# The down-projection of a hybrid decoder block: split fp32 weights in 512-column streams against plain fp32 in 64-column strips

### What does this kernel compute?

```
h2 = rmsnorm(x, norm_ffn)
up = causal_dwconv(h2 @ w_up, conv_w, conv_b)      # 1024 -> 2 x 2816, width 3
gate, val = split(up, 2)
x = x + (silu(gate) * val) @ w_down                # 2816 -> 1024
return rmsnorm(x, norm_final)
```

### What was edited?

Down-projection with the roles as in the rest of the kernel. Each down unit is used as it was loaded, in plain fp32, as the stationary operand. For each of its 8 blocks of 128 output features there are two matmuls with 64 stationary columns each (`COLS`), whose outputs are partitions 0 to 63 and 64 to 127 of the block's quarter of bank 4 or 5. The moving operand is the gated product of the 64 tokens, kept whole (`gg`, [128, 22, 64]). The sum over the 22 units stays in PSUM, with features on partitions.

So these go: `down_hi`, `down_rest`, the rings `dh` and `wr`, the two split products of VectorE, `dsum` and the fold. The 32 KB per partition of `dh` become 8 more weight slots, 23 in all, free from M7 on. The sum of squares no longer uses VectorE's reduce: 16 matmuls with ones (64 columns each) add up the 8 blocks of `sq2` in PSUM.

```
-DRING = 8
-DN_POOL = [k for k in range(UPC) if k < DRING or k % 3 == 1]
+DN_BANK = 4
+COLS = [slice(64 * i, 64 * i + 64) for i in range(2)]
...
-        gg, ggs = put("gg", [P, 2, OWN]), put("ggs", [P, UPC, 2, OWN], F32R)
+        gg = put("gg", [P, UPC, OWN])
...
-        spans += [(X + 4 * K * i, free3) for i in range(DRING, (H_END - X) // (4 * K))]
+        spans += [(X + 4 * K * i, free3) for i in range((H_END - X) // (4 * K))]
...
-                for k in {7: [0, 1], 8: [2, 3, 4], 9: [5, 6, 7]}.get(b, []):
-                    down_hi(k)
-            for k in range(DRING, UPC):
-                down_hi(k)
-            a.wait_ge(dn_mm, 1)
-            A.activation(dsum[:, 0], psum(5), ACT.Copy).then_inc(dsum_ok, 1)
...
-                low = rests[place[INDEX[f"DN{k}"]][0]]
-                pe.wait_ge(*((d_lo_g, DN_POOL.index(k) + 1) if k in DN_POOL else
-                             (d_lo_v, 1 + sum(i not in DN_POOL for i in range(k)))))
+                w = unit(f"DN{k}")
                 if k % 2 == 0:
                     pe.wait_ge(gg_ok, k // 2 + 1)
-                for h in range(2):
-                    cols = slice(512 * h, 512 * h + 512)
-                    for part, w in enumerate((dh[:, k % DRING], low)):
-                        ins = M.matmul(psum(5 + h), ggs[:, k].rearrange("p a b -> p (a b)"), w[:, cols],
-                                       start=(k == 0 and part == 0), stop=(k == UPC - 1 and part == 1))
-                    if k == UPC - 1:
+                for o in range(KT):
+                    for cols in COLS:
+                        ins = M.matmul(quarter(DN_BANK + o // 4, o % 4)[cols, 0:OWN], w[:, o, cols], gg[:, k],
+                                       start=(k == 0 and o % 4 == 0), stop=(k == UPC - 1), skip_group_check=True)
+                    if k == UPC - 1 and o % 4 == 3:
                         ins.then_inc(dn_mm, 1)
...
-            for h in range(2):
-                pe.wait_ge(dsum_ok, h + 1)
-                for o in range(4):
-                    ins = M.matmul(quarter(3 + h, o)[:, 0:OWN], dsum[:, h, P * o:P * o + P], c("fold"),
-                                   start=True, stop=True)
-                ins.then_inc(fold_mm, 1)
-            pe.wait_ge(acc2_ok, 2)
-            M.matmul(psum(7)[:, 0:OWN], ones[:], acc2[:, 1, 0:OWN], start=True, stop=True).then_inc(ss2_mm, 1)
+            for o in range(KT):
+                if o % 4 == 0:
+                    pe.wait_ge(fsq_ok, o // 4 + 1)
+                for cols in COLS:
+                    ins = M.matmul(psum(7)[cols, 0:OWN], ones[:, cols], sq2[:, o, 0:OWN],
+                                   start=(o == 0), stop=(o == KT - 1))
+            ins.then_inc(ss2_mm, 1)
...
             def gated(b):
                 v.wait_ge(sl_ok, b + 1)
-                own.inc(V.tensor_tensor(gg[:], sl[:, b % 2], cv[:, b % 2, 1:4:2], ALU.mult))
-                hi, rest = (ggs[:, 2 * b:2 * b + 2, i] for i in range(2))
-                tt(hi, sl[:, b % 2], cv[:, b % 2, 1:4:2], ALU.mult)
-                V.tensor_tensor(rest, gg[:], hi.bitcast(F32), ALU.subtract).then_inc(gg_ok, 1)
+                V.tensor_tensor(gg[:, 2 * b:2 * b + 2], sl[:, b % 2], cv[:, b % 2, 1:4:2], ALU.mult).then_inc(gg_ok, 1)
...
-            V.tensor_reduce(acc2[:, 1, 0:OWN], sq2[:, :, 0:OWN].rearrange("p a b -> p b a"), AX,
-                            ALU.add).then_inc(acc2_ok, 1)
```

More of the change, by code:

```diff
@@ L249, in build @@
         assert at_[0] <= END
-        dh = at("dh", [P, DRING, KT * P], F32R, X)
-        dsum = at("dsum", [P, 2, 512], F32, TT)
         bank = [ctx.enter_context(nc.psum_tensor(f"bank{i}", [P, 512], F32)) for i in range(8)]
@@ L287, in build @@
         spans += [(H + 32 * K - 4 * K * (i + 1), free2) for i in range((H + 32 * K - H_END) // (4 * K))]
-        spans += [(X + 4 * K * i, free3) for i in range(DRING, (H_END - X) // (4 * K))]
+        spans += [(X + 4 * K * i, free3) for i in range((H_END - X) // (4 * K))]
         slots = [at(f"w{i}", [P, KT, P], F32, offset) for i, (offset, _) in enumerate(spans)]
-        rests = [at(f"wr{i}", [P, KT * P], F32R, offset) for i, (offset, _) in enumerate(spans)]
         free = [f for _, f in spans]
@@ L307, in build @@
         w_in = [sem(f"w_in{i}") for i in range(len(slots))]
-        d_hi, d_lo_v, d_lo_g, dn_mm, dsum_ok, fold_mm = (sem(n) for n in (
-            "d_hi", "d_lo_v", "d_lo_g", "dn_mm", "dsum_ok", "fold_mm"))
+        dn_mm, fsq_ok = sem("dn_mm"), sem("fsq_ok")
         w_hi, w_lo, w_done = sem("w_hi"), sem("w_lo"), sem("w_done")
@@ L352, in own_inputs @@
             return [vown[:, i].rearrange("p i (q t) -> p (i q) t", q=4) for i in range(2)]
[L354 to L359, removed]
         block = ctx.enter_context(nc.Block())
@@ L475, in _ @@
                       tmp3(OT), last=xo_ok)
-            for k in DN_POOL:
-                down_rest(g, N, k, d_lo_g)
         @block.scalar
@@ L671, in _ @@
             A.activation(nt[:, 1], nt[:, 0], ACT.Sqrt).then_inc(sd2_ok, 1)
[L673 to L681, removed]
             for b in range(UPC // 2):
@@ L1532, in _ @@
             gated(UPC // 2 - 1)
[L1534 to L1539, removed]
             for h in range(2):
-                v.wait_ge(fold_mm, h + 1)
+                v.wait_ge(dn_mm, h + 1)
                 blk = slice(4 * h, 4 * h + 4)
-                tt(xf[:, blk], x1[:, blk, HALO:NQ], quarters(3 + h, OWN), ALU.add)
-                tt(sq2[:, blk, 0:OWN], xf[:, blk], xf[:, blk], ALU.mult)
-            V.tensor_reduce(acc2[:, 1, 0:OWN], sq2[:, :, 0:OWN].rearrange("p a b -> p b a"), AX,
-                            ALU.add).then_inc(acc2_ok, 1)
+                tt(xf[:, blk], x1[:, blk, HALO:NQ], quarters(DN_BANK + h, OWN), ALU.add)
+                V.tensor_tensor(sq2[:, blk, 0:OWN], xf[:, blk], xf[:, blk], ALU.mult).then_inc(fsq_ok, 1)
+            v.wait_ge(fsq_ok, 2)
             tt(xf[:], xf[:], lt("gfin").unsqueeze(2).to_broadcast([P, KT, OWN]), ALU.mult)
```

### Where does the old version spend its time?

How to read it: one execution, slowest core, us unless ns; L and a number is a source line. 1 busy time by engine, 2 the same in 40 slices (tenths; PEclk the granted TensorE clock), 3 DMA queues, 4 the chain that set the end, 5 groups by cost and what they waited for, 6 DMA issues and landing times.

```text
span 398.9 us, 5818 instructions; the slowest of 8 cores (383.1 to 398.9 us)
## 1 busy us (share of the span) xinstructions
PE 348.5 (87%) x2321; PEld 298.7 (75%) x2321; DVE 254.3 (64%) x505; ACT 100.8 (25%) x170; POOL 135.0 (34%) x126
## 2 busy tenths in 40 slices
PE   0789999999849899979978999999999999985582
PEld 0468888989849757745645799999999999963361
DVE  0875988994999965792579111112653645799956
ACT  3861061125002363230312221000100002336701
POOL 0723110058888999440043000000000004665900
PEclk9979999999987767855885888888899999998987
DMA  8994454896749703300310125997779988898000
GB/s 208 345 307 138 159 212 173 143 264 199 237 116 297 273 2 105 105 2 0 105 53 2 54 58 161 308 328 246 231 260 285 317 290 306 275 305 276 0 0 27
DMA packets 23934, 71.51 MB, mean 179 GB/s; under 512 B 6411, under 2 KB 6795, under 8 KB 23779
## 3 DMA queue, kind: packets, MB, share of 16 engines
q1 hardware_dynamic: 18432, 66.33, 51.9%
q10 hardware_dynamic: 5475, 4.81, 4.9%
HBM read 69.82 MB, written 1.31 MB: 178 GB/s over the span
## 4 chain that ended last, share of the span: by engine, by line
PE 58%; DVE 19%; POOL 14%; DMA 3%; ACT 3%; issue 2%; ACTq 0%; DVEq 0%; POOLq 0%
PE bank L1000 23%; PE bank L730 11%; POOL otab L390 4%; POOL tmpp L390 4%; PE bank L702 4%; PE bank L703 3%; PE bank L704 3%; DVE wr L358 3%; PE bank L921 3%; PE bank L913 2%; PE bank L1029 2%; DVE hl L1084 2%; POOL wr L358 2%; DMA late<-in_late 2%; PE bank L750 2%
## 5 line engine op out<-in xcount | busy, mean ns | idle before, releaser
L1000 PE MATMUL bank<-h,w 128*128 128x128 f32 x704 | 82.8, 283 | 0.3 <-DVE h L1491 0.3
L1000 PEld LDWEIGHTS bank<-h,w 128*128 128x128 f32 x704 | 82.3, 199 | 0.5 <-DVE h L1491 0.5
L358 POOL TENSOR_TENSOR wr<-w,dh 128x1024 fp32r<-128x1024 f32 x12 | 32.8, 2760 | 133.0 <-ACT dh L681 133.0
L730 PEld LDWEIGHTS bank<-hn,w 128*128 128x128 f32 x320 | 42.7, 214 | 1.6 <-issue 0.7
L730 PE MATMUL bank<-hn,w 128*128 128x128 f32 x320 | 43.3, 298 | 0.0
L702 PE MATMUL bank<-hh,wh 128*128 128x512 f32 x64 | 28.6, 446 | 14.3 <-DVE wl L1077 12.3
L1029 PE MATMUL bank<-dh,ggs 128*128 128x512 f32 x44 | 20.2, 459 | 11.0 <-DVE wr L358 8.3
L702 PEld LDWEIGHTS bank<-hh,wh 128*128 128x128 f32 x64 | 13.3, 208 | 19.0 <-DVE wl L1077 12.3
L703 PE MATMUL bank<-hl,wh 128*128 128x512 f32 x64 | 27.1, 423 | 0.0
L704 PE MATMUL bank<-hh,wl 128*128 128x512 f32 x64 | 26.9, 420 | 0.0
L913 PE MATMUL bank<-diag,prob 88*128 88x88 f32 x96 | 17.4, 347 | 6.6 <-DVE diag L1430 6.6
(11 more groups left out here) (273 smaller groups left out, 656.2 us busy)
## 6 DMA issues: line engine op xcount, KB each, us to landing
w<-in_wst SPq DMA_DIRECT2D x122, 512.0 KB, 5.7
x<-in_xT SPq DMA_DIRECT2D x4, 512.0 KB, 10.2
pre<-in_pre ACTq DMA_DIRECT2D x1, 1546.0 KB, 13.9
u_scr<-uraw ACTq DMA_DIRECT2D x4, 256.0 KB, 2.4
uin<-u_scr ACTq DMA_DIRECT2D x8, 110.0 KB, 7.8
mask<-in_mask ACTq DMA_DIRECT2D x1, 528.0 KB
cst<-in_cst ACTq DMA_DIRECT2D x1, 359.5 KB, 7.8
rt<-in_pos ACTq DMA_DIRECT2D x1, 256.0 KB, 17.3
```

The lines of the kernel that those rows point to most:

```text
L358: N.tensor_tensor(rests[s][:], slots[s][:].rearrange("p a b -> p (a b)"), dh[:, k % DRING].bitcast(F32), ALU.subtract).then_inc(ready, 1)
L730: ins = M.matmul(out, w[:, first + k], x_[:, step * k + at:step * k + at + P], start=(k == 0), stop=(k == n - 1))
L1000: ins = M.matmul(out, w[:, k], x_[:, NQ * k:NQ * k + P], start=(k == 0), stop=(k == KT - 1))
```

### How fast was the old version?

| | us |
|---|---|
| median of 3 runs | 387.07 |
| lowest, highest run | 386.75, 401.12 |
| profiled execution, span of its slowest core | 398.9 |
| spans of its 8 cores | 383.1 to 398.9 |
| TensorE busy, of 398.9 | 348.5 (87%) |
| VectorE, ScalarE, GpSimd busy | 254.3, 100.8, 135.0 |

### What happened to the run time?

Faster: a run takes 4.0% less time than it did.

The changed kernel takes 372.2 us (median of 4 runs, 370.52 to 382.43), the kernel before 387.05 beside it. The ratio to it is 0.9597, with a 95% interval of 0.9554 to 0.9640: 15.6 us saved. Predicted were 367.0 us, so 20.1 saved. The direction and the range hold; about 4.5 us of the gain are missing.

What follows compares the result with a forecast made beforehand. The prediction took the down-projection to be bound by splitting on VectorE and GpSimd, not by multiplying. From the median 387.07 it took 16.6 us for the stage and 3.5 for the tail: 367.0 us, range 363.5 to 376.5.

Steps and rivals of the forecast that it cites:

- What bounds the stage: Down-projection before the change: splitting on VectorE and GpSimd, not multiplying, bounds it; TensorE sat idle 9.2 us before its matmuls.
- part 1: Down-projection: the split's copies, subtractions and products vanish with their waits; gg stays hidden, with 14 us to spare.
- The price of a strip's record: Down-projection: each record of the 64-column matmuls takes 29.5 ns, as in the chunk sums with 55 moving columns.
- part 2: Down-projection's new matmuls: 704 records at 29.5 ns take 20.8 us for 37.4 now, 16.6 us less.
- rival D: Down-projection: strips serialised, each load costing a full-width one's 112 ns; stage 78.8 us, end 425; 4%.
- Weights, cost 0: Down-projection: loads run a whole ring ahead and end near 338, so TensorE waits for no weights; cost 0.
- The stage before: Down-projection of the kernel before, on core 2: 37.4 us from first to last matmul start, 88 records.
- The tail: From the last down matmul to the last VectorE product: 5.3 us instead of 8.8, so 3.5 less.
- The sum: Whole kernel: core 2's 383.1 less 16.6 and 3.5 gives 363.0; the median 387.07 less 20.1 gives 367.0 us.
- A: Down-projection: one strip's loads don't hide under the other's matmuls; stage 41.5 us, end 387.7, no change; 5%.
- B: Down-projection: the clock is granted low in a stage of small matmuls; stage 38.6 us, end 384.8; 4%.
- C: Down-projection: weights arrive only at the transfers' pace; stage 34.5 us, end 380.7; 2%.

### Why the prediction came out as it did

- **What bounds the stage, and part 1** (the split, with its waits and gg): right. No wait for VectorE, GpSimd or gg is left, and the last gg product ended near 338 on core 2, 17 us before record 641, the first that needs it.
- **The price of a strip's record**: 29.5 ns predicted, 29.2 to 29.5 measured; 704 of them take 20.5 us without a stop, for 20.8. L791 was the right row, and 64 moving columns for 55 cost nothing. The Trainium skill's page "TensorEngine Tiling (Array Packing)", Key Properties, says that tiles load and multiply in parallel. These traces agree: two strips at 29.4 ns a record, four at 14, where one of full width takes 111.5.
- **The step that failed** is part 2's sum, 704 x 29.5 = 20.8 us with "no idle time of TensorE in it": it bounded the stage by the records' own pace and by the weights, and left out that their instructions must be fetched too. The stage measured 23.5 us on average. Eight times the records in a shorter stage is 5.5 pieces of 16 KB at a moment when the weights fill the transfers. Stops of 1.6 to 3.0 us a core at record 155, with smaller ones behind, are the greater part of the missing gain. That 372.2 still lies in the range is partly luck: the range was made for another price of a record and for small shifts, the price came out right, and the stops used the room. The text even named the eightfold number of records, as an argument for rival D, and did not ask who brings them.
- **Weights, cost 0**: right on waits for weights. But the cover was taken for free: the loads, ending near 338 by my text (whose own terms, 240 and 93, add up to 333), ended at 342 on core 2 and at 347 on the slowest core, and their traffic is what delays the fetch.
- **The stage before** was taken as core 2's 37.4 us; over eight even cores it averages 36.6. That is 0.8 us of gain that was never there.
- **The tail**: 5.3 predicted, 5.4 measured.
- **The sum**, with means over even cores: the stage 36.6 to 23.5, so 13.1 instead of 16.6; the tail 3.4 instead of 3.5. That makes 16.5 a core. The slowest core's time moved 15.6; the last microsecond lies in the spread between cores (365.2 to 370.9 in the profile after), of which two parts are seen. Core 3's 549 records after its stop took 17.75 us, for 16.2 to 16.6 on other cores, at a mean clock of 0.90. And the up-projection, put at no change, is 0.2 us longer on every core. The rest I did not settle.
- **The rivals**: A, B and C did not occur. D did not, and the run at full width shows what half of it would have cost.

### What carries over to other kernels?

When a stage's matmuls get smaller, price their instructions as well as their time: count the records between two fetches, multiply by the record's duration, and set it beside the pace at which instructions arrive, and beside the bulk transfers that run then. An idle time with no releaser at regular counts of records is the sign of it. Narrow matmuls on different column strips pay only by their overlap, so alternate the strips and stop at the width at which the supply of instructions becomes the bound: here four strips had nothing more to win. And a mechanism priced from one core should be averaged over all cores of an even execution first.

### What did the runs show of the hardware?

- Instructions for TensorE came in pieces of 127 to 128 records (16 KB), and with 4 GB/s of other traffic they came once per 3.3 to 3.9 us where TensorE waited for them. With 64-column strips at the high clock and weights moving (317 GB/s on core 3), a transfer began 2.9 to 4.8 us after TensorE had crossed the border before; without weights, 0.1 to 0.7 us in the run without loads.
- fp32 matmuls on two 64-column strips ran at 29.4 ns a record, on four 32-column strips at 14, at full width at 111.5, all with 64 moving columns at clock 1.00. Four records in turn on one of two 64-column strips, then four on the other, ran at 36.2 ns.
- Two unit loads of 0.5 MB on their way did not keep the transfers busy: SyncE's queue issued one per 2.4 us on average at the end of the up-projection and after it, where four kept pace with one unit per 1.8 us.
